# Differential attention: the last two diagonal steps of a unit made one, with one exponential of 384 columns a map

### Which function is being tuned?

```python
lam = jnp.exp(jnp.sum(lp[0] * lp[1])) - jnp.exp(jnp.sum(lp[2] * lp[3])) + lambda_init
def block(args):
    i, qb = args
    qpos = i * Q_BLOCK + jnp.arange(Q_BLOCK)
    s = jnp.einsum('bqhcd,bkhcd->bhcqk', qb, k_sh).astype(jnp.float32)
    s = jnp.where(kpos[None, :] <= qpos[:, None], s, -jnp.inf)
    p = jax.nn.softmax(s, axis=-1)
    a = p[:, :, 0] - lam * p[:, :, 1]
    return jnp.einsum('bhqk,bkhe->bqhe', a.astype(v_sh.dtype), v_sh)
...
o = rms_norm(o, subln_g) * (1.0 - lambda_init)
return o.reshape(B, S, H * 2 * d) @ w_out
```

### Which lines change?

The steps j = 2 and j = 3 become one step of key blocks 4r + 2 and 4r + 3. Block 4r + 2 keeps columns 256 to 511 of the bank; block 4r + 3 (128 queries) goes to columns 128 to 255. The exponential takes columns 128 to 511 of both banks, 768 elements in place of 512 and 256. The step's products are the four of j = 2 and the two of j = 3. A unit has 4r + 3 steps, the whole 288 in place of 320. The second and third epilogue groups both follow this step. The masks, score columns and products are the same in number. The fillers are placed anew on the shorter list of steps.

```diff
-    STEPS = [(r, h, kb) for r in RNG for h in range(8) for kb in range(4 * r + 4)]
+    STEPS = [(r, h, kb) for r in RNG for h in range(8) for kb in range(4 * r + 3)]
...
         for h in range(6):
-            put(4 * h + 9, ("t", 0, h))
-        for c, p in enumerate((7, 10, 14, 16, 19, 23, 26, 30)):
+            put(3 * h + 7, ("t", 0, h))
+        for c, p in enumerate((6, 8, 9, 11, 12, 14, 17, 20)):
             put(p, ("q", c, 1))
...
-            n = 4 * r + 4
+            n = 4 * r + 3
             for h in range(7):
-                put(S0[r] + n * (h + 1) + 6, ("t", r, h))
+                put(S0[r] + n * (h + 1) + (5 if r == 1 else 6), ("t", r, h))
...
-        places = {1: (7, 8, 12, 16, 20, 24, 28, 32, 36, 40, 44, 47, 50, 53, 56, 59, 61),
-                  2: (9, 12, 19, 24, 31, 36, 43, 48, 55, 60, 67, 72, 76, 80, 84, 87, 91)}
+        places = {1: (6, 7, 9, 11, 14, 16, 18, 21, 24, 28, 31, 35, 38, 42, 45, 49, 52),
+                  2: (9, 11, 16, 22, 27, 33, 38, 44, 49, 55, 60, 66, 70, 74, 77, 80, 84)}
...
-            put(S0[3] + (9, 16, 24, 32, 40, 48, 56, 64)[dc], ("c", dc, 2))
+            put(S0[3] + (9, 15, 24, 30, 38, 45, 53, 60)[dc], ("c", dc, 2))
         put(S0[3] + 41, ("n", 0))
-        put(S0[3] + 80, ("cs", 2))
+        put(S0[3] + 75, ("cs", 2))
         put(S0[3] + 108, ("n", 1))
...
             diag = kb >= 4 * r
+            parts = [(kb, w, w)] + ([(kb + 1, 128, 384)] if kb == 4 * r + 2 else [])
             if diag:
+                for n, (b, c, q) in enumerate(parts):
+                    for m in range(2):
+                        pe.matmul(PS(s % 2 * 2 + m)[:, c:c + 128], lhsT=ident_bf, rhs=maskneg, start=(n == 0), stop=False, skip_group_check=True)
+            for b, c, q in parts:
                 for m in range(2):
-                    pe.matmul(PS(s % 2 * 2 + m)[:, w:w + 128], lhsT=ident_bf, rhs=maskneg, start=True, stop=False, skip_group_check=True)
-            for m in range(2):
-                half = slice(m * 64, m * 64 + 64)
-                mm = pe.matmul(PS(s % 2 * 2 + m)[:, w:512], lhsT=kTb[half, h, kb * 128:(kb + 1) * 128], rhs=QO[r % 2][half, h, w:512],
-                               start=not diag, stop=True, skip_group_check=diag)
+                    half = slice(m * 64, m * 64 + 64)
+                    mm = pe.matmul(PS(s % 2 * 2 + m)[:, c:c + 512 - q], lhsT=kTb[half, h, b * 128:(b + 1) * 128], rhs=QO[r % 2][half, h, q:512],
+                                   start=not diag, stop=True, skip_group_check=diag)
             mm.then_inc(*t_st.inc(s))
...
+            if kb == 4 * r + 2:
+                for m in range(2):
+                    mm = pe.matmul(ACC(6 + m), lhsT=pT[s % 3][:, m, 128:256], rhs=vaug[r][:, 3, h, :], start=False, stop=True, skip_group_check=True)
             mm.then_inc(*t_pv.inc(s))
...
-            w = width(s)
+            w = width(s) if kb < 4 * r + 2 else 128
...
-            if j == 3:
-                dve.wait_ge(t_pv.sem, t_pv[s])
+            if j == 2:
                 dve.reciprocal(out=rcp[:, 6:8].rearrange("p (a b) -> p a b", b=1), in_=PS(6, 258, 0).rearrange("p (a b) -> p a b", b=129)[:, :, 128:129]).then_inc(*t_e.inc((u, "r2")))
```

More of the change, by code:

```diff
@@ L1644, in At_pool @@
                 presum("n1", xr[1][:, i, :], (c_xp.sem, c_xp[1, 7]), i)
-            if kb == 4 * r + 3:
+            if kb == 4 * r + 2:
                 unit((r, h))
@@ L1782, in exps @@
         def exps(s):
+            r, h, kb = STEPS[s]
             act.wait_ge(t_st.sem, t_st[s])
@@ L1797, in At_act @@
                         evict(key)
-                if r == 0 and kb == 3:
+                if r == 0 and kb == 2:
                     squares((r, h))
```

### Where does the old version spend its time?

One profiled execution on the slowest core, in us unless ns is written; L12 is line 12 of the kernel. 1 busy time (PEld: TensorE's weight loads), 2 busy tenths in 40 slices (PEclk: granted clock), 3 DMA queues, 4 the chain that ended last, 5 costly groups with the idle time before them and its releaser, 6 DMA issues.

```text
span 2352.1 us, 36094 instructions; the slowest of 8 cores (2338.7 to 2352.1 us)
## 1 busy us (share of the span) xinstructions
PE 2076.6 (88%) x11533; PEld 987.9 (42%) x11533; DVE 1163.5 (49%) x1897; ACT 1116.4 (47%) x1717; POOL 812.5 (35%) x823
## 2 busy tenths in 40 slices
PE   4789999984969999999999988798988899999991
PEld 1334444441433444444444444455554344444440
DVE  2454545440336771598144354635363775179603
ACT  3546656561335543344332365466775454344420
POOL 3334343330332330354131145353582433045303
PEclk7899999996989999999999998899999999999996
DMA  9113121005114434244433323122121445324433
GB/s 279 43 28 46 19 37 19 2 1 108 54 54 76 77 71 87 40 81 88 84 54 46 50 37 46 28 42 33 26 36 28 72 74 95 66 46 79 73 65 143
DMA packets 62932, 142.83 MB, mean 61 GB/s; under 512 B 3872, under 2 KB 18464, under 8 KB 62752
## 3 DMA queue, kind: packets, MB, share of 16 engines
q0 software_dynamic: 44592, 106.05, 27.1%
q1 hardware_dynamic: 18160, 34.47, 4.5%
HBM read 238.16 MB, written 8.39 MB: 105 GB/s over the span
## 4 chain that ended last, share of the span: by engine, by line
PE 73%; DVE 9%; issue 6%; ACT 4%; DMA 3%; POOL 3%; SPq 1%; DVEq 0%; POOLq 0%; ACTq 0%
PE psum L983 20%; PE psum L992 13%; PE psum L699 5%; PE psum L1707 5%; PE psum L418 4%; PE psum L392 4%; PE psum L405 4%; PE psum L1734 3%; PE psum L1487 3%; PE psum L1695 3%; PE psum L1476 2%; DMA wout<-a_w_out 1%; PE psum L934 1%; DVE acc L1166 1%; DVE hbf L1129 1%
## 5 line engine op out<-in xcount | busy, mean ns | idle before, releaser
L983 PE MATMUL psum<-xnh,wu 128*128 128x512 bf16 x2816 | 615.9, 381 | 13.2 <-DMA wu<-w_up 7.1
L983 PEld LDWEIGHTS psum<-xnh,wu 128*128 128x128 bf16 x2816 | 275.8, 98 | 352.3 <-issue 26.8
L1787 ACT ACTIVATE pT<-psum 128x1024 bf16<-128x1024 f32 (+1 forms) x320 | 270.9, 897 | 143.8 <-PE psum L1695 140.5
L992 PE MATMUL psum<-mT,wd 128*128 128x512 bf16 x1408 | 319.1, 384 | 0.7 <-DMA wd<-w_down 0.7
L916 POOL TENSOR_TENSOR mT<-sgf,acc 128x1024 bf16<-128x1024 bf16 x88 | 192.9, 2192 | 350.8 <-DVE acc L1169 350.7
L1166 DVE SCALAR_TENSOR_TENSOR acc<-psum,small,acc 128x1023 f32<-128x1023 f32 x176 | 225.7, 1282 | 83.1 <-ACT acc L1073 73.6
L1073 ACT ACTIVATE acc<-psum,small 128x1022 f32<-128x1022 f32 (+1 forms) x176 | 209.3, 1201 | 81.5 <-PE psum L983 57.3
L1169 DVE SCALAR_TENSOR_TENSOR acc<-psum,small,acc 128x1022 f32<-128x1022 f32 x176 | 225.4, 1281 | 18.4
L992 PEld LDWEIGHTS psum<-mT,wd 128*128 128x128 bf16 x1408 | 139.0, 99 | 171.3 <-issue 9.9
L1707 PE MATMUL psum<-vaug,pT 128*128 128x129 bf16 x2176 | 193.2, 229 | 19.8 <-DVE of L1813 12.2
L1707 PEld LDWEIGHTS psum<-vaug,pT 128*128 128x128 bf16 x2176 | 137.8, 101 | 87.6 <-issue 72.6
(11 more groups left out here) (193 smaller groups left out, 2688.5 us busy)
## 6 DMA issues: line engine op xcount, KB each, us to landing
wu<-w_up POOLq DMA_DIRECT2D x88, 512.0 KB, 5.2
wd<-w_down POOLq DMA_DIRECT2D x32, 704.0 KB, 6.4
x<-xT SPq DMA_DIRECT2D x4, 2048.0 KB, 19.3
xs<-xT SPq DMA_DIRECT2D x4, 2048.0 KB, 9.0
ring<-b_w_q_blocks POOLq DMA_DIRECT2D x32, 256.0 KB, 3.8
outT<-x SPq DMA_DIRECT2D x4, 2048.0 KB, 15.3
ring<-b_w_out_blocks POOLq DMA_DIRECT2D x27, 256.0 KB, 3.8
wvg<-a_w_in POOLq DMA_DIRECT2D x6, 1024.0 KB, 11.9
```

The source lines that it names most:

```text
L983: m = pe.matmul(PS(bb + rr), lhsT=self.wu[ws][:, kc, j * 128:(j + 1) * 128], rhs=self.xnv(rr)[:, kc, :], start=(kc == 0), stop=(kc == 7))
L992: m = pe.matmul(PS(self.dbank(i)), lhsT=self.wd[dc % 2][:, k, :], rhs=self.mT[:, k, rr * 512:(rr + 1) * 512], start=(k == 0), stop=(k == 21))
L1787: act.activation(out=pT[s % 3][:, :, w:512], in_=psum[:, s % 2 * 1024:s % 2 * 1024 + 1024].rearrange("p (a b) -> p a b", a=2)[:, :, w:512] ...
```

### What were the times without the change?

| | us |
|---|---|
| median of 3 runs | 2352.78 |
| profiled execution, its own time | 2353.8 |
| span of its slowest core (6) | 2352.1 |
| spans of the eight cores | 2338.7 to 2352.1 |

### What happened to the run time?

The kernel needs nearly the same time, 0.35% less.

The change takes 2344.5 us (median of its runs) against 2352.8 before; the ratio of the two (after over before, as in every ratio below) is 0.9965, with a 95% interval of 0.9952 to 0.9979. That is 8.3 us faster, in the range (2338 to 2366), and about four times the 2 us that were forecast. The slowest core's span goes from 2352.1 to 2342.9 us.

What follows compares the result with a forecast made beforehand. Attention was taken as TensorE-busy (81 to 90%), with waits at unit boundaries on ACT's and DVE's queues and half-clock stretches. Row 0 +4.5, row 1 -8.3, row 2 +2.2, row 3 -0.5 gave -2.1: 2351 us, range 2338 to 2366.

Steps and rivals of the forecast that it cites:

- Fewer instructions, taken at nothing: All attention units: one exponential fewer each saves 1.6 us of ACT in all, beside TensorE, so counted as nothing.
- Row 0, +4.5: Block row 0: ACT evicts fillers behind longer exponentials; heads 2 to 7 +5.7, taken as +4.5 us, bounds 0 and +8.
- The loop: Row 0: last square, merged and next unit's first exponential (1.62 us), eviction, filler; period 7.9 us, 8.5 with a first-step filler.
- Row 1, ordinary boundaries, -0.9 and -3 for the clock: Row 1: earlier eviction hides the filler, -0.15 a unit, six times; two of five half-clock fillers recover, -3 us.
- Row 1, residual update and end, -3 and -1.4: Row 1: transposition two steps behind a filler's eviction; update stretch 20.1 to 17.1 us, the row's end -1.4 us.
- the three crowded fillers: Row 1, heads 1 and 2: three fillers and the transposition close together load POOL; taken as nothing, upper end +4 us.
- Rows 2 and 3, +0.32 at a boundary: Next unit's score block moves ahead of P, end of the second diagonal step's products: row 2 +2.2, row 3 +1.9 us.
- P + 4.45: Rows 2 and 3: next unit's products 6 and 7 start 4.45 us after the second diagonal step's products end, unchanged.
- the wait for the statistics: Row 3's end: second norm's statistics matmul waited 1.8 us for POOL; its later place gives -1.8, perhaps -0.6 more.
- The slower one: Rows 0, 2 and 3 pay in full and the clock gives nothing back: +9, 2362 us; chance 0.28.
- The faster one (2342): Row 1 mostly keeps 2.4 GHz, 26 us at half clock become 8; row 0 pays only +2: -10.6; chance 0.2.
- That nothing matters: DVE's epilogue bounds every boundary and the saved exponential is hidden: 2352.8 us; chance 0.07.

Runs made afterwards that it cites:

- experiment 8: The whole change with the merged exponential split again into 512 and 256 elements; rows 57.6, 106.6, 130.9, 149.0 us against the change's 57.0, 106.7, 131.0, 149.5.
- experiment 3: The whole change with row 1's transposition one step later, at the merged step; 2380.5 us, ratio 1.0113 to the kernel before.
- experiment 4: The kernel before, old steps, with row 1's transposition one step earlier and two Q fillers moved one step; 2337.1 us in the profiled execution.
- experiment 9: The kernel before with one Q filler of row 1 moved from step 53 to 51; heads 5 to 7 take 48.4 us against 48.7.
- experiment 11: Old steps, row 1's fillers at the change's places, row 0's transposition evicted earlier, row 3's statistics later; 2336.0 us, ratio 0.9929 to before.
- experiment 7: The whole change with row 0's eight Q fillers moved, none at the merged step; 2338.2 us, ratio 0.9943 to the kernel before.

### Why the prediction came out as it did

*Direction and bound.* Faster, by less than the 2% that were named, and inside the range. The likeliest case was 2350.7, and 2344.5 lies outside the band of 2346 to 2356 given to it: the mechanisms were mostly right and the sizes off, by +2.5 us in row 0, -4.1 in row 1, -3.9 in row 2 and +1.3 in row 3, so that some of the errors cancelled. The term that failed most is the one for the clock in row 1.

*Fewer instructions, taken at nothing.* Holds (experiment 8).

*Row 0, +4.5; measured +7.0.* The loop is shown: the eviction stands behind 1.59 us of exponentials (1.62 forecast), and one period with one filler is 7.87 us (7.9). The step that failed is the sum over the heads. Heads 2 to 7 took 6.0, 8.4, 8.6, 8.0, 9.7 and 8.0 us, 48.6 together, where the forecast had three of 8.5, two of 7.9 and one of 5.0, 46.3; before they took 40.7, so the term was +7.9 and not +5.7. In head 6 the clock fell on five of the eight cores, and it took 9.7 to 9.9 us there and 7.9 on the other three. Heads 0 and 1 gave back 0.9 us, near the 1.2 that took the term from +5.7 to +4.5. The row was named at 53 to 55 us and came to 57.0.

*Row 1, ordinary boundaries, -0.9 and -3 for the clock.* Heads 2 to 5 went from 54.0 to 47.3 us, -6.7, and the four of them had 3.4 us each at the lower clock before and none after. If TensorE was the bound all that time, this is worth 4 x 3.4 / 2 = 6.8, an estimate, so the clock can be nearly all of it. The term was mis-sized: I took two of five fillers back, and four came (head 1 kept its 3.4 us). The stall ahead of the filler was also misread: 1.52 us in its line, not "some 2". The instruction that does it, the eviction ahead of group two, is shown in both directions (experiments 3 and 4). Experiment 4, with the same clock in these heads, has them at 45.2 us, another 2.0 less, so stalls count beside the clock.

*Row 1, residual update and end, -3 and -1.4.* Heads 6 and 7 together: 36.3 before, 29.6 after, -6.8. Part of the reason failed: moving a filler away from the transposition gives nothing (experiment 9), and in the trace of after a filler still waits 4.98 us for DVE there. As the new places put part of the update into head 5, heads 5 to 7 are the fairer sum: 48.7 us before, 43.1 with the transpositions alone moved (experiment 4), 40.3 with the change's places on the old steps (experiment 11), 40.4 after. So 5.6 us come from the transpositions, some 2.8 from the other places, clock included, and nothing from the merged step. Head 1, with the three crowded fillers that I had put at nothing, took 1.9 us more.

*Rows 2 and 3, +0.32 at a boundary.* The block is ahead of P as forecast, but heads 2 to 5 of row 2 grew by 0.4 us together, not 1.3. The term missed two returns in the rows above: the four score matmuls issued together take 0.11 us less, and DVE's second and third group run through without a wait, P + 4.10 where the prediction said that P + 4.45 would stay. Row 2 came out at -1.7, with 3.4 us less of the lower clock, worth up to the same 1.7: at equal clock, by this estimate, nothing. Row 3 was +0.8 for -0.5: head 6, which had the wait for the statistics, went from 23.6 to 19.4, but heads 0, 5 and 7 grew by 1.4, 1.1 and 2.4; head 0 has 3.4 us more of the lower clock in it, and what lengthened the other two was not tried.

*The rivals.* The slower one rested on the clock giving nothing back, and fails with that. The faster one (2342) came nearer than the forecast. It had the right reason, less of the lower clock in row 1 (29.0 us became 13.7, where it had 26 become 8), and the wrong part, a cheap row 0. That nothing matters is, by experiments 4, 7, 8 and 11, true of the merged step as far as the times tell, and false of the diff, which moved the fillers too.

### What carries over to other kernels?

A change of the step list is two changes where other work is placed by step number; measure the placement alone on the old list before crediting the new one. Here the same gain and more came from moving the transposition of each head of row 1 by one step (and two Q fillers by one, to make room), because DVE, which works its list in order, then evicted it ahead of an epilogue group and not behind. Where TensorE waits in each period of a loop, look which eviction ends the wait and what stands in front of it in its queue, then at the granted clock: stalls of 1.5 to 1.9 us a head that shrank to 0.5 to 1.3 went with 3.4 us less of the lower clock a head, worth up to 1.7.

### What was unexpected of the hardware?

- The lower clock fell on heads 2 to 5 of row 1 alike (3.4 us each in the medians over the cores), with stalls of 1.92, 1.64, 1.63 and 1.52 us ahead of their first fillers. After, with 1.29, 1.01, 1.00 and 0.50 us (core 6, where the records are complete), it fell on none of them (29.0 to 13.7 us at the lower level in the row). With 4.4 us of stall, 44.4 us of the row ran at the lower level. The length of the stall alone does not tell it: head 6 of before had one of 2.14 us and no lower clock.
- Score matmuls of 64 rows for the two maps, in pairs: 0.32 us for 512 columns, 0.27 for four matmuls of 256 and 128 columns issued together, against 0.22 + 0.16 as two pairs.
- An ACTIVATE saved returned 0.05 us of spacing by the rows before, and nothing of the time.
